# Silu of the convolution branch in one ScalarE operation, in a hybrid mixer and expert layer

## The diff under test

For each half, ScalarE's sigmoid into row S, its affine copy within row C, and VectorE's product into row V are replaced by one ScalarE activation, Silu, from row C to row V with the same scale and bias. It signals `gn_out` itself. `gn_aff` and `gn_silu` are gone.

```diff
                 g, b = vec[:, V_GNG + i:V_GNG + i + 1], vec[:, V_GNB + i:V_GNB + i + 1]
                 e.wait_ge(gn_sil, i + 1)
-                step.link(e.activation(rows[:, S[i], LO:HI], rows[:, C[i], LO:HI], ACT.Sigmoid,
-                                       scale=g, bias=b))
-                e.activation(rows[:, C[i], LO:HI], rows[:, C[i], LO:HI], ACT.Identity, scale=g, bias=b
-                             ).then_inc(gn_aff, 1)
+                e.activation(rows[:, V[i], LO:HI], rows[:, C[i], LO:HI], ACT.Silu, scale=g, bias=b).then_inc(gn_out, 1)
...
-            def gn_silu(i):
-                e.wait_ge(gn_aff, i + 1)
-                e.tensor_tensor(rows[:, V[i], mid], rows[:, C[i], mid], rows[:, G[i], mid], ALU.mult
-                                ).then_inc(gn_out, 1)
-
...
             centre(1, 3, 4)
             pool_mix(0)
-            gn_silu(0)
             pool_mix(1)
             gn_mult(1)
             e.wait_ge(seg_out, NS * (G_U + 1))
             lru_conv(0)
-            gn_silu(1)
             u_low(0)
```

## The computation

```python
def conformer_conv(u, dw_w, dw_b, gn_g, gn_b, pw_w, pw_b):
    a, g = jnp.split(u, 2, axis=-1)
    v = a * jax.nn.sigmoid(g)
    v = depthwise_conv(v, dw_w, dw_b, CONV_WIDTH // 2, CONV_WIDTH // 2)
    v = jax.nn.silu(group_norm(v, gn_g, gn_b, CONV_GROUPS))
    return v @ pw_w + pw_b
```

## Baseline

| what | before |
|---|---|
| time, median of 3 | 2672.39 us |
| profiled execution, its own time | 2673.06 us |
| span of its trace | 2671.2 us |
| PE busy | 2481.7 us (93%) |
| DVE busy | 1750.3 us (66%) |
| ACT busy | 1136.5 us (43%) |
| POOL busy | 490.9 us (18%) |
| chain that ended last, by engine | PE 83%, DVE 10%, issue 2%, ACT 2%, DMA 2%, SPq 1% |

### Profiler output for the unedited kernel

How to read it: one execution, slowest core, us unless ns; L and a number is a source line. 1 busy time by engine, 2 the same in 40 slices (tenths; PEclk the granted TensorE clock), 3 DMA queues, 4 the chain that set the end, 5 groups by cost and what they waited for, 6 DMA issues and landing times.

```text
span 2671.2 us, 43140 instructions
## 1 busy us (share of the span) xinstructions
PE 2481.7 (93%) x15962; PEld 2208.9 (83%) x15962; DVE 1750.3 (66%) x2114; ACT 1136.5 (43%) x1652; POOL 490.9 (18%) x347
## 2 busy tenths in 40 slices
PE   6999999989995399999999999999999999999980
PEld 5644455568784399999999999999999999999980
DVE  6799776677456666576666655755766666657544
ACT  5102645561232144444454444444444544444433
POOL 0000023310000113132132131231321321312201
PEclk9999999999996599999999999999999999999995
DMA  8000211048664276686686776866866867768638
GB/s 175 24 16 9 82 33 31 14 150 265 235 222 140 74 207 164 181 224 162 190 211 158 206 192 160 224 166 179 223 165 190 210 160 203 195 159 221 171 80 297
DMA packets 656265, 425.31 MB, mean 159 GB/s; under 512 B 30592, under 2 KB 633216, under 8 KB 655104
## 3 DMA queue, kind: packets, MB, share of 16 engines
q1 hardware_dynamic: 628480, 385.46, 50.3%
q0 software_dynamic: 27648, 37.77, 7.5%
HBM read 357.09 MB, written 66.06 MB: 158 GB/s over the span
## 4 chain that ended last, share of the span: by engine, by line
PE 83%; DVE 10%; issue 2%; ACT 2%; DMA 2%; SPq 1%; POOL 0%; ACTq 0%; DVEq 0%; POOLq 0%
PE ps L1324 42%; PE ps L1341 21%; PE ps L1105 8%; DVE rows L1444 6%; PE ps L1196 4%; PE ps L1211 4%; PE ps L1073 2%; PE ps L1228 1%; DMA fin_x<-resid 1%; ACT rows L905 1%; DVE over_t L1705 1%; PE ps L1054 1%; SPq L454 0%; PE ps L1147 0%; DVE wo_l L1533 0%
## 5 line engine op out<-in xcount | busy, mean ns | idle before, releaser
L1324 PE MATMUL ps<-x_h,w_l 128*128 128x288 f32 x2816 | 830.5, 295 | 18.8 <-issue 18.8
L1324 PE MATMUL ps<-x_l,w_h 128*128 128x288 f32 x2816 | 828.9, 294 | 0.0
L1324 PE MATMUL ps<-x_h,w_h 128*128 128x288 f32 x2816 | 828.9, 294 | 0.0
L1736 DVE TENSOR_TENSOR w_l<-raw,w_h 128x1024 fp32r<-128x1024 f32 (+1 forms) x480 | 637.6, 1328 | 276.9 <-ACT w_h L989 276.5
L989 ACT ACTIVATE w_h<-raw 128x1024 fp32r<-128x1024 f32 (+1 forms) x480 | 545.6, 1143 | 452.7 <-PE ps L1341 272.3
L1324 PEld LDWEIGHTS ps<-x_h,w_l 128*128 128x128 f32 x2816 | 529.4, 188 | 18.8 <-issue 18.8
L1324 PEld LDWEIGHTS ps<-x_l,w_h 128*128 128x128 f32 x2816 | 529.4, 188 | 0.0
L1324 PEld LDWEIGHTS ps<-x_h,w_h 128*128 128x128 f32 x2816 | 529.3, 188 | 0.0
L737 POOL DMA_INDIRECT resid<-y_rows,idx_cur x144 | 250.3, 1738 | 964.7 <-ACT y_rows L1004 930.3
L1341 PE MATMUL ps<-h_h,w_l 128*128 128x288 f32 x1408 | 414.0, 294 | 0.0
L1341 PE MATMUL ps<-h_l,w_h 128*128 128x288 f32 x1408 | 414.0, 294 | 0.0
(11 more groups left out here) (231 smaller groups left out, 2503.1 us busy)
## 6 DMA issues: line engine op xcount, KB each, us to landing
raw<-w_gate SPq DMA_DIRECT2D x176, 512.0 KB, 4.4
raw<-w_up SPq DMA_DIRECT2D x176, 512.0 KB, 4.3
raw<-w_down SPq DMA_DIRECT2D x128, 704.0 KB, 5.9
n_x<-x SPq DMA_DIRECT2D x72, 128.0 KB, 5.3
e_x<-x SPq DMA_DIRECT2D x18, 512.0 KB, 4.6
resid<-e_x SPq DMA_DIRECT2D x18, 512.0 KB, 3.2
s_x<-resid SPq DMA_DIRECT2D x18, 512.0 KB, 4.6
resid<-s_r SPq DMA_DIRECT2D x18, 512.0 KB, 3.0
```

What stands on the lines that cost most here:

```text
L1324: ins = e.matmul(ps[:, bank, 0:SLOTS], lhs(k), rhs[:, k, 0:SLOTS], start=m == 1, stop=m == 3 * KD)
L1736: e.tensor_tensor(w_l[:, m % SPLIT, 0:k * P], raw[:, m % RAW, 0:k * P], w_h[:, m % SPLIT, 0:k * P].bitcast(F32), ALU.subtract).then_inc(lo ...
```

## Expected

TensorE's wait for VectorE's second-half silu product was taken as the bound; closing the 4.00 us gap and its clock drop ends the last eviction 5.8 us earlier, nearly all reaching the end: 2666.5 us, 8 in 10 between 2664.0 and 2670.0.

## Measured

Change in run time: -0.2%.

The changed kernel takes 2666.26 us (median of 14 runs, 2664.05 to 2668.03), against 2671.02 us for the kernel before (14 runs, 2669.35 to 2674.47). The ratio is 0.998, with a 95% interval of 0.9973 to 0.9988: faster by 4.8 us, between 3.2 and 7.2 us by the interval. That is 0.18%, a small gain, but one clear of the noise.

A forecast was written before the change was run, and what follows sets the result against it.

The forecast's parts named there:

- What waits last: Pointwise products, second half: TensorE's 4.00 us idle for VectorE's silu product closes, ScalarE ending at 308.96 before TensorE asks at 311.10.
- What held the product back: Second half's silu product on VectorE: it needs ScalarE's affine copy and queues behind the LRU convolution.
- One half counts: Convolution branch: the first half is off the path, its output due only at 304.50, so its removed operations give nothing.
- The affine copy gives nothing directly: ScalarE, convolution branch: removing the affine copy itself gives nothing directly.
- Silu costs what sigmoid costs: ScalarE, second half: the one silu operation takes about the sigmoid's 2.32 us and ends at 308.96.
- The clock: TensorE behind the 4.00 us gap: the drop in granted clock, averaging 0.83 between 310 and 320 us, goes too.
- The sum: End of the pointwise products: the last eviction on ScalarE ends near 320.8 instead of 326.59, 5.8 us earlier.
- To the end: LRU tiles, output projection and experts follow by dependencies, so nearly all 5.8 us reach the end.
- The way it could have failed: Experts' start: the clock's rise shifts; 12 us more at half clock would cost 6 us, giving about 2672.5 us.

## Review

### Why the prediction was right

The main cause of the measured outcome: VectorE's product for the second half of the convolution branch, queued behind the LRU convolution, kept TensorE idle for 4.0 us in the middle of the pointwise products, and behind that gap the granted clock fell to 0.50 of 2.4 GHz, its lower level; ScalarE's silu needs no such product. With ScalarE's silu in one operation but a VectorE pass kept in the product's place the kernel took 2672.95 us against the 2671.88 us that the kernel before took in the runs beside it (ratio 0.9999, 0.999 to 1.0008), and TensorE idled 3.95 us; with the affine copy put back and no VectorE pass, 2666.62 us (ratio 0.9979, 0.997 to 0.9988).

Point by point ("the stage" is the time from the first pointwise product's start to the last eviction's end, 22.09 us before and 16.13 us after):

- **What waits last.** The prediction said that TensorE's 4.00 us wait for the product would close, since the silu would end near 308.96 us and TensorE asks at 311.10. It ended at 308.78, and the 40 matrix instructions became one unbroken piece of 15.62 us, from 21.58 us.
- **What held the product back.** It named two things, ScalarE's affine copy and the queue behind the LRU convolution on VectorE. Both are in the trace before: the affine copy was done at 311.31 us, the convolution let the product begin at 312.48, and TensorE had asked at 311.10. Taking away the affine copy alone gave nothing (the 2672.95 us above). Moving the product ahead of the convolution alone was not run; by these rows some 2.8 us of the gap would have stayed (an estimate). What removed the gap was that no VectorE pass is left.
- **One half counts.** It said that the first half's removed operations give nothing. With the first half alone changed: 2673.56 us (ratio 1.0004, 0.9995 to 1.0013). With the second half alone: 2666.64 us (ratio 0.9978, 0.9968 to 0.9987), and the stage as short as with both. What VectorE saved in the first half turned into waiting: 4.38 us instead of 1.89 ahead of the next norm product.
- **The affine copy gives nothing directly.** With the copy kept, TensorE idled 0.26 us and the stage grew by 0.53 us out of 5.96, which is too little for the medians to tell (2666.62 against 2666.26 us). In the changed kernel its 2.3 us are idle time on ScalarE before the LRU input's high part, which waits for VectorE until 311.86 us as it did before.
- **Silu costs what sigmoid costs.** Both took 2.32 us on 128x2320, behind one table load of 1283 ns. By the Trainium skill, "ScalarE: Activation LUTs", section "What ACT_TABLE_LOAD costs", an activation runs at one rate per element whatever the function; the trace agrees, with 2322 ns on 128x2320 for the sigmoid and for the silu.
- **The clock.** It said that the drop behind the gap would go too. The granted clock was 1.00 between 310 and 320 us, from 0.83. With four extra matmuls in the kernel before, which kept TensorE at work through 3.4 us of the gap while nothing was made ready earlier, the 24 matrix instructions behind it took 9.29 us instead of 10.98: 1.69 us. The Trainium skill, "TensorE: Matmul & The Clock Gate", Part 1, has the array's clock gated down to 1.2 GHz when it idles and back to 2.4 GHz under work; the traces agree: before, the clock was down to 0.50 from 316 to 319 us, just behind the gap, and it stayed at 1.00 when the engine was kept at work.
- **The sum.** Predicted: last eviction 5.8 us earlier, at 320.8. Measured: 320.46, 6.13 us earlier, 0.17 us of it from ahead of the stage. The 5.96 us are 4.00 of gap, 1.69 of clock, and 0.27 for stopping and starting again, the same 0.27 that the kernel with the affine copy put back showed beyond its gap. The prediction had no term for the last, and its clock term, 1.8 us by its sum, was 0.1 too large.
- **To the end.** It said that nearly all would arrive. In the profiled executions the output projection began 6.13 us earlier, the experts 5.87 us earlier, and the span was 6.0 us shorter. The last two are partly luck of the pair: with the second half alone changed the traced execution began its experts 7.3 us earlier than before, with the affine copy put back only 1.8, though their stages are within 0.6 us of each other. The medians of 14 runs differ by 4.8 us (3.2 to 7.2 by the interval); whether the 1.0 us that is missing from 5.8 was lost on the way or is scatter stays open. A gain of over 0.2% (5.3 us) had been given 0.62 and one within 0.2% only 0.35; the medians fall within 0.2%, and the interval reaches to both sides of that line. The predicted 2666.5 us stands beside a measured 2666.26; part of that closeness is chance, as it was reckoned from a median of 2672.39 of three runs, where fourteen gave 2671.02.
- **The way it could have failed.** The named danger was that the clock would rise 12 us later when the experts begin. The instructions turned short 5.2 us after their first matmul before (923.1 us) and 4.5 us after it with the change (916.5 us): no loss.

### What to carry to other kernels

Price a fused activation by where the removed operations stood in each engine's order, not by their busy time: of two identical removals here (2.3 us on ScalarE and 2.6 us on VectorE each), one was worth everything and the other nothing. Find the last releaser of the bottleneck engine's gap, look for a second one that was ready almost as late (here the affine copy, 1.2 us before the product could begin), check what becomes the next releaser (here TensorE's own queue, 2.2 us behind the new signal), and add the clock's share when the gap is one that let the granted clock fall.

### What the runs showed of the hardware that had not been expected

The same idle gap does not cost the same each time. Behind gaps of 4.00 and 3.99 us in the pointwise products the same 24 matrix instructions took 10.98 us in the kernel before and 11.82 in the one with the first half alone changed, and 9.29 at the full clock: 1.69 and 2.53 us lost. The windows show the difference (stretch, its us, busy us and instructions of PE, PEld, DVE, ACT and POOL, granted clock, DMA share, GB/s). In the kernel before, the clock still stood at 1.00 when TensorE went back to work at 315.10, fell behind that, and was back before 320:

```profile
314.00:315.00 1.00, 0.00 (x0) 0.00 (x0) 1.00 (x2) 0.17 (x1) 0.00 (x0) 1.00 0.00 0
315.00:316.00 1.00, 0.90 (x2) 0.56 (x3) 1.00 (x2) 0.00 (x0) 0.18 (x1) 0.85 0.00 0
319.00:320.00 1.00, 1.00 (x4) 0.52 (x3) 0.00 (x0) 0.37 (x2) 0.00 (x0) 0.94 0.00 0
```

With the first half alone changed it had fallen 1.7 us before TensorE went back to work at 315.66, and the instructions ran at the lower level for longer:

```profile
314.00:315.00 1.00, 0.00 (x0) 0.00 (x0) 1.00 (x1) 0.73 (x1) 0.00 (x0) 0.50 0.00 0
320.00:321.00 1.00, 1.00 (x3) 0.47 (x2) 0.00 (x0) 0.16 (x1) 0.00 (x0) 0.60 0.00 0
```

A larger case comes later in every execution. Ahead of the early output projection TensorE idles some 6.4 us and starts at the lower clock level. In the changed kernel's trace (timeline of TensorE; 0.63 us an instruction at the lower level, 0.39 at the higher):

```profile
569.15 0.76 PE L1193 MATMUL ps<-wo_h,e_l 128*128 128x512 f32 x1 [6.46 <-DVE e_l L1529]
...
571.42 0.63 PE L1193 MATMUL ps<-wo_h,e_h 128*128 128x512 f32 x1
571.85 0.45 PE L1193 MATMUL ps<-wo_h,e_l 128*128 128x512 f32 x1
572.14 0.39 PE L1193 MATMUL ps<-wo_l,e_h 128*128 128x512 f32 x1
```

and in the trace of the kernel with the VectorE pass kept:

```profile
575.51 0.77 PE L1194 MATMUL ps<-wo_h,e_l 128*128 128x512 f32 x1 [6.46 <-DVE e_l L1537]
...
580.76 0.63 PE L1194 MATMUL ps<-wo_h,e_l 128*128 128x512 f32 x1
581.19 0.58 PE L1194 MATMUL ps<-wo_l,e_h 128*128 128x512 f32 x1
581.61 0.40 PE L1194 MATMUL ps<-wo_h,e_h 128*128 128x512 f32 x1
```

The same instructions, behind the same 6.46 us of idling, ran at the lower level for 2.7 us in one execution and 5.7 us in the other. Instructions start 0.43 us apart at the lower level and 0.23 at the higher, so about 1.4 us differ at this one place.

A third place decides more. At the start of the second part of the output projection TensorE idles for something that the profile does not name, for a time that differs between executions (timeline of TensorE, first the changed kernel, then the one with the affine copy put back):

```profile
671.87 0.47 PE L1208 MATMUL ps<-wo_h,mix_l 128*128 128x512 f32 x1 [1.48 <-issue]
```

```profile
674.57 0.47 PE L1210 MATMUL ps<-wo_h,mix_l 128*128 128x512 f32 x1 [3.38 <-issue]
```

In five of the seven traces the idle time was 1.18 to 2.35 us and the block of matmuls behind it took 11.0 us. In the two with 3.26 us (first half alone changed) and 3.38 us (affine copy put back), the clock fell and the same block took 12.6 us. In the execution with the affine copy put back, 1.9 us more of waiting and 1.6 us of clock are what set it back against the changed kernel. From the start of the early output projection to that of the experts the seven traces take 341.2 to 346.3 us, and from there to the end 1752.1 to 1753.3. The seven traces are of seven kernels, but these differ only ahead of both stretches. So most of the 4 to 6 us over which executions of one kernel scatter probably arises in the first of them; what makes the unnamed wait longer in some executions was not tried.
